# A one-layer Griffin and MLP trunk on 8 cores: modulation sums shared between TensorE and VectorE, down projection in plain fp32, a token scale for the second norm

**Profiler page.** One profiled execution on the slowest core, in us unless ns is written; L12 is line 12 of the kernel. 1 busy time (PEld: TensorE's weight loads), 2 busy tenths in 40 slices (PEclk: granted clock), 3 DMA queues, 4 the chain that ended last, 5 costly groups with the idle time before them and its releaser, 6 DMA issues.

```text
span 1205.8 us, 10929 instructions; the slowest of 8 cores (1182.7 to 1205.8 us)
## 1 busy us (share of the span) xinstructions
PE 999.6 (83%) x4160; PEld 676.7 (56%) x4160; DVE 1001.5 (83%) x877; ACT 672.6 (56%) x585; POOL 33.8 (3%) x37
## 2 busy tenths in 40 slices
PE   4648379999999668898878788969888898888887
PEld 1546368888886445564444445645555555555555
DVE  3787699997988678788878878779999888889887
ACT  2130245666556285664555545666776666666665
POOL 0000000000000007100000000000000000000001
PEclk9658589878888779889998899979999999999999
DMA  9999598886776989999999999979999999999993
GB/s 293 334 332 339 189 332 251 252 258 203 255 222 219 331 244 348 337 335 335 344 338 341 343 335 341 340 267 339 339 338 341 340 335 337 338 338 344 338 339 130
DMA packets 55166, 369.36 MB, mean 306 GB/s; under 512 B 7851, under 2 KB 9803, under 8 KB 11083
## 3 DMA queue, kind: packets, MB, share of 16 engines
q1 hardware_dynamic: 55115, 368.67, 91.5%
HBM read 368.12 MB, written 0.52 MB: 306 GB/s over the span
## 4 chain that ended last, share of the span: by engine, by line
PE 41%; DMA 25%; DVE 19%; ACT 7%; issue 4%; POOL 2%; SPq 1%; DVEq 0%; ACTq 0%; POOLq 0%
DMA raw<-w_dn 9%; DVE w_lo L1126 9%; PE ps L600 7%; PE ps L602 6%; PE ps L601 6%; PE ps L606 6%; PE ps L607 6%; PE ps L608 6%; DMA raw<-ada_w 5%; ACT w_hi L835 5%; DVE acc L1140 4%; DMA raw<-w_gb 4%; DMA raw<-w_pa 3%; DMA raw<-w_ul 2%; DMA raw<-w_pb 2%
## 5 line engine op out<-in xcount | busy, mean ns | idle before, releaser
L1126 DVE TENSOR_TENSOR w_lo<-raw,w_hi 128x2048 fp32r<-128x2048 f32 (+1 forms) x254 | 569.0, 2254 | 109.3 <-ACT w_hi L835 107.1
L835 ACT ACTIVATE w_hi<-raw 128x2048 fp32r<-128x2048 f32 (+1 forms) x254 | 473.7, 1877 | 231.0 <-DMA raw<-w_x 38.7
L601 PE MATMUL ps<-w_hi,h_hi 128*66 128x512 f32 (+1 forms) x704 | 291.0, 413 | 0.0
L602 PE MATMUL ps<-w_lo,h_hi 128*66 128x512 f32 (+1 forms) x704 | 290.5, 413 | 0.0
L1140 DVE SCALAR_TENSOR_TENSOR acc<-raw,cact,acc 128x1024 f32<-128x1024 f32 x172 | 221.1, 1286 | 40.5 <-DMA raw<-ada_w 36.0
L600 PE MATMUL ps<-w_hi,h_hi 128*66 128x512 f32 x480 | 197.5, 412 | 53.5 <-DVE w_lo L1126 47.8
L602 PEld LDWEIGHTS ps<-w_lo,h_hi 128*66 128x66 f32 (+1 forms) x704 | 102.7, 146 | 72.2 <-issue 14.1
L601 PEld LDWEIGHTS ps<-w_hi,h_hi 128*66 128x66 f32 (+1 forms) x704 | 103.3, 147 | 64.5 <-issue 11.6
L606 PE MATMUL ps<-h_hi,w_lo 128*128 128x512 f32 x256 | 111.3, 435 | 23.5 <-DVE w_lo L1126 19.1
L600 PEld LDWEIGHTS ps<-w_hi,h_hi 128*66 128x66 f32 x480 | 68.5, 143 | 108.5 <-DVE w_lo L1126 59.0
L600 PE MATMUL ps<-w_hi,h_lo 128*66 128x512 f32 (+1 forms) x224 | 98.1, 438 | 33.5 <-DVE w_lo L1126 33.4
(11 more groups left out here) (154 smaller groups left out, 851.9 us busy)
## 6 DMA issues: line engine op xcount, KB each, us to landing
raw<-ada_w SPq DMA_DIRECT2D x96, 1024.0 KB, 17.1
raw<-w_ua SPq DMA_DIRECT2D x44, 1024.0 KB, 18.4
raw<-w_ul SPq DMA_DIRECT2D x44, 1024.0 KB, 19.4
raw<-w_dn SPq DMA_DIRECT2D x43, 1024.0 KB, 17.7
raw<-w_x SPq DMA_DIRECT2D x16, 1024.0 KB, 17.1
raw<-w_gr SPq DMA_DIRECT2D x16, 1024.0 KB, 16.8
raw<-w_gb SPq DMA_DIRECT2D x16, 1024.0 KB, 19.7
raw<-w_ga SPq DMA_DIRECT2D x16, 1024.0 KB, 19.6
```

Source lines behind the costliest of these rows:

```text
L601: pe.matmul(out, a_hi, b_hi, start=False, stop=False)
L602: return pe.matmul(out, a_hi, b_lo, start=False, stop=stop)
L835: act.activation(hi[:, part], full[:, part], ACT.Copy).then_inc(hi_made, 1)
L1126: v.tensor_tensor(lo[:, part], full[:, part], hi[:, part].bitcast(F32), ALU.subtract).then_inc(lo_made, 1)
```

**Starting point.**

| what | us |
|---|---|
| median of 3 runs (range) | 1195.71 (1195.36 to 1198.15) |
| profiled execution | 1207.53 |
| span of its slowest core, core 6 | 1205.8 |
| spans of the eight cores | 1182.7 to 1205.8 |
| busy on core 6: PE, DVE, ACT, POOL | 999.6, 1001.5, 672.6, 33.8 |
| bytes moved by a core | 369.36 MB |

**Computes.**

```python
c_act = jax.nn.silu(c)                                   # one vector of 2048
mod = c_act @ ada_w + ada_b                              # 2048 x 12288: six blocks of 2048
sh1, sc1, gt1, sh2, sc2, gt2 = split(mod, 6)
h = rms_norm(x, norm_mix_g) * (1 + sc1) + sh1            # x: 512 x 2048
x_rnn, g_rnn, x_pool, g_br = split(h @ w_in + b_in)      # 2048 | 2048 | 1024 | 4096 columns
xr = causal_dwconv(x_rnn, conv_w, conv_b)
ya = rg_lru(xr, ...) * gelu(g_rnn)                       # 8 heads of 256 channels, a scan over tokens
yb = multiscale_pool(x_pool, ...)                        # trailing means over 2, 4, 8, 16 tokens
gate_a, gate_b = split(sigmoid(g_br), 2)
x = x + gt1 * ((gate_a * (ya @ proj_a) + gate_b * (yb @ proj_b)) @ w_out)
h = rms_norm(x, norm_ffn_g) * (1 + sc2) + sh2
up = causal_dwconv(h @ w_up, ffn_conv_w, ffn_conv_b)     # 2048 x 11264
u_act, u_lin = split(up, 2)
x = x + gt2 * ((silu(u_act) * u_lin) @ w_down)           # 5632 x 2048
out = rms_norm(x, final_g)
```

**Patch.** Six things change.

- **Modulation units.** 5 of 8 units of the early blocks and 3 of 8 of the others are summed on PE. A unit is now four plain fp32 matmuls: `cact`, repeated over 32 columns, stands still, 512 weight columns move, and the four write to four different groups of 32 partitions of one PSUM bank. `acc_sum` adds DVE's running sum in the same way, ACT copies the bank out (`keep_sums`), and `reduce` folds it with four small matmuls. All 64 late `ada` units are loaded in the heads' periods, eight in each, none later. The ring for `ada` grows to seven slots, that for `x` shrinks to three.
- **Heads.** `keep_rec(h - 1)` moves behind the z copy of the next period. The first half of head 2 is loaded and multiplied in the early stage. PE's window halves are cut in quarters, with unit sums between them.
- **Down projection.** Its 44 units aren't split. `down` multiplies raw fp32 weights by fp32 activations `uf`, 64 columns wide, alternating between the two halves of the PSUM partitions. `u_parts` and its two instructions for each group are gone.
- **Second norm.** The up products are made with `x2` times gain, split as they come; the norm becomes a scale for each token (`token`), applied when ACT copies the product's rows, and the shift `SH2` is a 67th row that the turning matmul adds.
- **Pooling windows** run on DVE. The chunk order is `gr 0, gr 1, xp 0, xp 1, gr 2, gr 3`.
- **Gate biases** come in four DMAs, not one.

```diff
-ADA_SLOTS, X_SLOTS = (0, 1, 2, 3, 4, 5), (6, 7, 8, 9)
+ADA_SLOTS, X_SLOTS = (0, 1, 2, 3, 4, 5, 6), (7, 8, 9)
...
+FIRST_HALVES = {(2, 0): ("x", 0, 0), (2, 3): ("x", 1, 0), (3, 0): ("x", 2, 0)}
+PE_EARLY, PE_LATE = (1, 3, 4, 6, 7), (2, 4, 7)
...
+def on_pe(i, q):
+    return q in (PE_EARLY if i < EARLY else PE_LATE)
...
+    return [(EARLY + h, q) for q in range(AQ)]
...
             def unit_sum(i, q):
                 key = ("ada", i, q)
                 pe.wait_ge(*loaded(key))
...
+                if (i, q) == pe_units[0]:
+                    pe.wait_ge(cact_ready, 1)
+                first = not any(on_pe(i, p) for p in range(q))
+                if first:
+                    if i >= EARLY:
+                        pe.wait_ge(mod_ready, i)
+                    elif i >= 2:
+                        pe.wait_ge(sums_kept, i - 1)
+                w = raw[:, raw_at[key][0]]
+                for j in range(UNIT // MC):
+                    t = AT * q + j * MC // AC
+                    mm = pe.matmul(ps[j * TILE:(j + 1) * TILE, ada_bank(i)], small["cact"][:, t:t + 1].broadcast_to([P, TILE]),
+                                   w[:, j * MC:(j + 1) * MC], start=first, stop=q == AQ - 1 and j >= AC // MC)
+                mm.then_inc(pe_summed, 1)
+            def acc_sum(i):
+                pe.wait_ge(mac, macs_before(i + 1))
+                for j in range(AC // MC):
+                    mm = pe.matmul(ps[j * TILE:(j + 1) * TILE, ada_bank(i)], ones[:, 0:TILE],
+                                   acc[:, i % 2, j * MC:(j + 1) * MC], start=False, stop=True)
+                mm.then_inc(acc_summed, 1)
+            def reduce(i):
...
                 if i:
                     pe.wait_ge(mod_ready, i)
...
+                for b in range(MC // P):
+                    mm = pe.matmul(mod_out(i, b, AC // MC, MC // P), sums[:, b * P:(b + 1) * P],
+                                   both[:, 0:(AC // MC - 1) * TILE + 1:TILE], start=True, stop=True)
+                mm.then_inc(reduced, 1)
...
+                pe.wait_ge(*loaded(key))
+                pe.wait_ge(uf_made, g + 1)
...
+                        pe.wait_ge(*loaded(key, 1))
+                    half = slice(t % 2 * OWN, (t % 2 + 1) * OWN)
+                    mm = pe.matmul(ps[half, DOWN_BANK + n], uf[:, g % 2, t], down_weights(key, t),
+                                   start=g == 0 and t < 2, stop=g == GROUPS - 1 and t >= QT - 2)
                 mm.then_inc(unit_done, 1)
...
+                    if chunk[0] in ("ua", "ul"):
+                        mm = pe.matmul(ps[:, turn_bank(chunk), t * m:(t + 1) * m], rows[0:SHIFTED, i % 2, t * P:(t + 1) * P],
+                                       const[0:SHIFTED, TURN_AT:TURN_AT + EXT], start=True, stop=True)
...
+            for h in range(2, HEADS):
+                i = EARLY + h
...
+                lru_gates(h - 1)
+                if h == 2:
+                    unit_sum(i - 1, 4)
+                unit_sum(i - 1, 7)
+                acc_sum(i - 1)
...
+                if h > 2:
+                    window_quarter(h + 1, 0, 0)
+                reduce(i - 1)
+                window_quarter(h + 1, 0, 1)
+                window_quarter(h + 1, 1, 0)
+                unit_sum(i, 2)
+                window_quarter(h + 1, 1, 1)
+                unit_sum(i, 4)
...
+            def high(key):
+                if key[0] == "dn":
+                    return
...
+            def keep_sums(i):
+                act.wait_ge(acc_summed, i + 1)
+                if i:
+                    act.wait_ge(reduced, i)
+                act.activation(sums[:], ps[:, ada_bank(i)], ACT.Copy).then_inc(sums_kept, 1)
...
+                if h < 2:
+                    keys = [None] + keys
                 if h:
-                    high(keys[0])
+                    if h > 1:
+                        high(keys[0])
+                    keep_sums(EARLY + h - 1)
+                    if h > 1:
+                        keep_rec(h - 2)
                     lru_decay(h - 1)
-                else:
-                    keys = keys[:1] + keys
...
-                if h:
-                    keep_rec(h - 1)
...
             def weight_low(key):
+                if key[0] == "dn":
+                    return
...
+                v.wait_ge(hi_made, split_at[key] + 1)
+                v.tensor_tensor(lo, full, hi.bitcast(F32), ALU.subtract).then_inc(lo_made, 1)
...
+                    if g >= 2:
+                        v.wait_ge(unit_done, chunk_end(("dn", g - 2)))
+                    v.tensor_tensor(uf[:, g % 2], silu[:], conv_l[:], ALU.mult).then_inc(uf_made, 1)
...
+            def windows(j):
...
+            def token_scale():
+                v.wait_ge(sum2, NQ)
+                v.wait_ge(token_set, 1)
+                v.tensor_scalar(token[0:EXT], ps[0:EXT, SUM_BANK, 0:1], 1.0 / D, EPS, ALU.mult, ALU.add).then_inc(var2, 1)
+                v.wait_ge(std2, 1)
+                step(v.reciprocal(token[0:EXT], token[0:EXT]))
+                v.tensor_tensor(token[0:EXT], token[0:EXT], const[0:EXT, ROW_AT:ROW_AT + 1], ALU.mult).then_inc(token_ready, 1)
```

More of the change, by code:

```diff
@@ L203, in slots @@
         last[slot] = key
-        if key[0] not in ("ada", "g"):
+        if key[0] not in ("ada", "g", "dn"):
             slot = pick(LATE_HI_ORDER if late else EARLY_HI, "hi")
@@ L575, in _ @@
             pool.memset(z[:, :, 0:PAD], 0.0).then_inc(pads_ready, 1)
-            pool.wait_ge(consts_in, 16)
-            for j in range(2):
-                windows(j)
-                pooled_low(j)
             for n in range(NQ):
@@ L630, in unit_sum @@
                     pe.wait_ge(mod_ready, i)
-                w = raw[:, raw_at[key][0]]
-                for m in range(HALF):
-                    o = pe_sum_at(q) + m
-                    for r in range(AT):
-                        t = AT * q + r
-                        mm = pe.matmul(ps[:, mod_bank(i), o:o + 1], w[:, r * AC + m * P:r * AC + (m + 1) * P],
-                                       small["cact"][:, t:t + 1], start=r == 0, stop=r == AT - 1)
-                mm.then_inc(pe_summed, 1)
@@ L647, in window_half @@
                     order = [(m, k) for k in range(NT // 2) for m in range(2)]
-                for m, k in order:
+                for m, k in order[part * NT // 2:(part + 1) * NT // 2]:
                     i, t = 2 * h + m, half * NT // 2 + k
@@ L655, in window_half @@
                                  start=t == 0, stop=t == NT - 1)
-                mm.then_inc(unit_done, 1)
+                if part == 1:
+                    mm.then_inc(unit_done, 1)
+            def window_half(h, half):
+                window_quarter(h, half, 0)
+                window_quarter(h, half, 1)
             def lru_gates(h):
@@ new lines, in _ @@
+            unit_sum(2, 1)
+            window_quarter(0, 0, 0)
+            unit_sum(2, 3)
+            unit_sum(2, 4)
+            window_quarter(0, 0, 1)
+            unit_sum(2, 6)
+            unit_sum(2, 7)
+            acc_sum(2)
+            window_quarter(1, 0, 0)
+            unit_sum(3, 1)
+            reduce(2)
+            window_quarter(1, 0, 1)
+            unit_sum(3, 3)
+            unit_sum(3, 4)
+            window_quarter(2, 0, 0)
+            unit_sum(3, 6)
+            unit_sum(3, 7)
@@ new lines, in _ @@
+            acc_sum(3)
+            reduce(3)
+            window_quarter(2, 0, 1)
+            window_half(0, 1)
+            window_half(1, 1)
+            unit_sum(4, 2)
+            unit_sum(4, 4)
+            window_quarter(2, 1, 0)
+            lru_gates(0)
+            unit_sum(4, 7)
+            acc_sum(4)
+            window_quarter(2, 1, 1)
+            reduce(4)
+            unit_sum(5, 2)
+            for h in range(2, HEADS):
+                i = EARLY + h
+                if h == 2:
+                    window_quarter(3, 0, 0)
+                lru_gates(h - 1)
+                if h == 2:
+                    unit_sum(i - 1, 4)
+                unit_sum(i - 1, 7)
+                acc_sum(i - 1)
@@ L1386, in _ @@
             for i in range(EARLY):
+                if i == 2:
+                    modulation(1)
+                    gain1(0)
                 for q in range(AQ):
@@ L1445, in _ @@
                     lru_var(h - 1)
-                macs(*ada[3])
+                    modulation(EARLY + h - 1)
+                macs(*ada[5])
                 weight_low(keys[2])
@@ L1480, in _ @@
                         add_down(0)
+                    if k == 0 and CH[c - 2][0] == "xp" and c >= 2:
+                        windows(CH[c - 2][1])
+                    if k == 3 and chunk == ("gr", NQ - 1):
+                        windows_low()
                     if units_of(chunk)[0][0] == "pw" and k == 2:
```

466 lines of the change are left out of this document (202 added, 264 removed).

**Effect.** Run time went down by 4.2%.

The changed kernel takes **1146.38 us** (median, 1145.03 to 1171.7), the kernel before 1195.53 on the same chip: a ratio of **0.958, 95% interval 0.956 to 0.960**. It is 49 us faster; the forecast was 1133, so 61 to 63 were expected. The profiled execution took 1146.54 us. In some executions of any of the kernels here the cores of one die, or of both, show a lower granted clock and the time is some per cent longer, as in the 1171.7: the medians contain these executions, the ratios do not.

What follows compares the result with a forecast made beforehand. Transfers at 340 GB/s take 1086.4 us; at most 107 us held back could be won, DVE bounding the heads. Gains 44.9 + 7 + 7 + 2.5 = 61.4; 1192.9 - 61.4 + 1.7 = 1133 us, range 1112 to 1188.

Steps and rivals of the forecast that it cites:

- z at 156: Early stage: modulation at 136 us instead of 145.8, so the first z comes at 156 us, 7 earlier.
- A unit sum at 1.7 us: Modulation sums on PE: four fp32 matmuls on array parts overlap partly, 1.7 us between bounds of 0.86 and 3.4.
- rival D: Heads: all four array parts work at once, a unit sum 0.86 us, transfers bound; 1122 us, chance 0.07.
- 0.43 us for a down matmul: MLP down projection: each fp32 matmul on half the array takes 0.43 us, against 0.86.
- 0.16 us for each change of the tiling: PE: each entry to and exit from another array tiling costs 0.16 us; 7 us in the heads.
- PE takes over as the bound, period 36 us, heads' end at 420: Heads: PE's period of 36 us exceeds DMA's 32.4 and DVE's 29.4; end at 420 us, gain 44.9.
- the ring of `ada` slots: Heads of the kernel before: DVE is the bound and the ring of `ada` slots stops the load queue.
- The copy of the states: Heads: the copy, 0.3 us on ACT, costs nothing in its new place; the old wait only tied ACT to DVE's end.
- Chunks: 12.2 to 5: Stage to 480 us: windows moved from POOL to DVE cut the loss from 12.2 to 5 us, gain 7.
- 480 to 780 us: 0: Chunk stage: 13 units (33 us) leave DVE, under cover of the transfers, so gain 0.
- Rival B: Heads: denser PE work brings some core a clock of 0.80 in most runs; 1184 or 1161 us, chance 0.12.
- Second norm: 7: Around the second norm: only the last quarter lies ahead of a product; loss 10.3 becomes 3.3 us, gain 7.

Runs made afterwards that it cites:

- Experiments 1: Changed kernel with unit and accumulator sums on all 128 array columns instead of 32: 1243.99 us median, 1201.62 profiled.
- 2: Changed kernel with one of eight units a head on PE instead of three, the other two on DVE: 1148.04 us, ratio to before 0.967.
- Experiment 4: Changed kernel with head 0's gate products first: 1142.63 us; second version, also head 1's gate products, block 4's modulation and block 5's sums earlier: 1146.76, 1144.57 (two chips).
- 7: Changed kernel with the down weights' high and low parts made again for all but the last unit: 1151.98 us, ratio to before 0.971.
- experiment 5: Changed kernel with 6 instead of 20 of the first 32 modulation units on PE, 26 on DVE: 1156.6 us, ratio to before 0.957.

**Why the prediction held, and where it did not.**

The sign and most of the mechanism held: the heads were the place, the hole ahead of them closed, the second norm's dip went, and the MLP stayed with its transfers. By the rows of core 4 the heads gave 22 us, the hole 17, the second norm 10, the chunks 9 and the tail 4, and the stage from 480 to 780 us took 7 back. Experiments 1, 2 and 4 bear on the heads and 7 on the tail; the old second norm was not put back, so its share is read from the rows alone. Step by step:

- *z at 156.* It came at 154.9. The time is near by luck and the reason wrong: the modulation was there at 132.8, not 136, and z took 22.1 us from it, not 20. "12 units stay on DVE, 20 go to PE, so DVE no longer trails" was the step that failed: with 26 on DVE it does not trail either. The count of rows behind a wait was read as work; the wait itself, one row further up, was not (experiment 5).
- *A unit sum at 1.7 us, because "the two passes of one matmul have the same columns and so can't overlap".* Mis-sized: 0.88. The two passes of one matmul do not overlap each other, but four matmuls on four parts do entirely, so the lower bound was the value, and rival D's. First what the row shows: 8 passes in 0.88 us, the time of one fp32 matmul in the earlier trace rows. The rule of the Trainium skill, "TensorE: Matmul & The Clock Gate", Part 3, that tiles start some 4 ns apart, agrees with this, here for four column tiles of fp32.
- *0.43 us for a down matmul.* It is 0.43: 16 passes end 3.59 us after they begin, and 8 passes (1107.19 to 1109.06) 1.87, so 4 matmuls more are 1.72. The 0.15 that is left over comes with the change of the tiling behind them:

```profile
1032.80 3.65 PE L719 MATMUL ps<-raw,uf 128*64 128x512 f32 x16
1036.39 1.11 PE L740 MATMUL ps<-const,rows 67*128 67x66 f32 x8
```

- *0.16 us for each change of the tiling.* Going in, the last matmul before these, at 1032.48, stands 0.32 us ahead of 1032.80 instead of 0.23: 0.09. Coming out costs the 0.15 above; for a unit sum 0.11, as the next matmul starts 0.99 us behind 271.29 where `acc_sum`, in the same tiling, starts 0.88 behind 252.00. So 0.20 to 0.24 us for the two changes, where the sum had 0.32. The Trainium skill, "TensorEngine Tiling (Array Packing)", Key Properties, says that such a change drains the array; the trace agrees that it costs something, this much.
- *PE takes over as the bound, period 36 us, heads' end at 420.* On core 4 the period is 32.7 and DMA the bound, as in D. On cores 6 and 7, which set the time, PE was the bound after all, at clocks of 0.93 and 0.92 and periods of 34.5 and 34.3, though with unit sums of half the forecast length. The last unit sum of the heads on core 4 stands at 418.4 nevertheless, and the last copy of the states near 419, where 420 was forecast. That is luck, two misses cancelled: some 20 us of PE that were not needed, and 19 us of a blocked queue that the sum did not have. **This is the term that was missing: the in-order load queue with one gate slot,** whose next user stands late in PE's new order. It was readable from the new order of loads and products; the prediction took the ring of `ada` slots as what stops the queue, and costed no load that waits behind another. Experiment 4 gives back 8 to 10 us of it on the clear cores.
- *The copy of the states: costs nothing, gains nothing while DVE is the bound.* Right before the change (2 to 3 us); 6 us in the changed kernel.
- *Chunks: 12.2 to 5.* 3.5 on core 4, but not by moving the windows: that is worth nothing.
- *480 to 780 us: 0.* The step looked at what leaves DVE and not at what takes its place: 13 more units of products. PE was busy 290.84 us of 300, where before had 253.33, and at a clock of 0.89 that lost 7 us more than before; at 0.98 it lost 1 us. Rival B had the clock, but placed it in the heads alone and at 0.80. (Its 252 us at 0.80 are 315, not 311, so its time is 1188 and not 1184; the range holds that too.)
- *Second norm: 7.* It is 10: the loss there is 0.1 us.
- *MLP: 0. Tail: 2.5.* The MLP's rate did not change. The tail's loss fell by 4; the splits alone are worth 5.8 there.
- *Core 4 stands for the time.* Before, core 4's span plus 1.7 us came within 1.1 of the median. Now cores 6 and 7 need 8 us more in the profiled execution, and 12 to 13 on chip B.

**What to carry to other kernels.**

When rows pile up behind a wait, price the wait, not the pile: move it before you lighten the engine. When PE or DVE work is reordered, read the new order against the in-order load queue, slot by slot; one resource with a single slot (here the gate weights) blocks loads whose own slots are free, and removing that block only shows the next one. Small fp32 products on separate column parts of the array run side by side at the price of one, which made the whole change possible.

**What the runs showed of the chip that was not expected.**

- Four fp32 matmuls with 32 standing columns each and 512 moving ones take 0.88 us together on four parts, and 3.43 us on the whole array. Two with 64 standing columns take 0.86 us together on two halves.
- Going from 128 to 32 or 64 standing columns and back cost 0.20 to 0.24 us.
- The granted clock differs between cores, executions and chips for the same code: 0.89 and 0.98 in the same 300 us on two chips. With PE 95% busy the stage moved 331 GB/s at the lower clock and 339 at the higher. On chip C the time of the same kernel ran from 1145.81 to 1168.69 us, while its cores at 0.925 or more stayed between 1122.4 and 1134.1.
- Taking 62 us of ScalarE's waiting away moved the end by 2 or 3 us.
